# A hybrid decoder layer on one core: the last expert item written out of the loop, w_down read by column blocks, and high-half products first

**Profile.** How to read it: one execution, slowest core, us unless ns; L and a number is a source line. 1 busy time by engine, 2 the same in 40 slices (tenths; PEclk the granted TensorE clock), 3 DMA queues, 4 the chain that set the end, 5 groups by cost and what they waited for, 6 DMA issues and landing times.

```text
span 1670.3 us, 23344 instructions
## 1 busy us (share of the span) xinstructions
PE 1379.6 (83%) x8519; PEld 792.3 (47%) x8520; DVE 908.9 (54%) x1783; ACT 524.9 (31%) x800; POOL 43.4 (3%) x62
## 2 busy tenths in 40 slices
PE   6999999999989999788677776777777777767675
PEld 5788887777877888522222222222222222222221
DVE  3789887378746655345344443534454544435354
ACT  5554454465544434112121121212121212212122
POOL 5000000000000011000000000000000000000000
PEclk9999999999999999789888898888999988989888
DMA  8743665655654656599999999999959999999994
GB/s 235 161 158 99 183 191 169 187 163 143 198 177 176 223 180 252 206 389 428 431 428 428 428 430 428 428 427 431 428 244 429 427 428 431 428 428 429 430 427 208
DMA packets 101917, 522.61 MB, mean 313 GB/s; under 512 B 19792, under 2 KB 24224, under 8 KB 76912
## 3 DMA queue, kind: packets, MB, share of 16 engines
q1 hardware_dynamic: 100176, 519.12, 79.2%
q0 software_dynamic: 1264, 1.83, 0.5%
q10 hardware_dynamic: 432, 1.06, 0.2%
HBM read 515.42 MB, written 2.10 MB: 310 GB/s over the span
## 4 chain that ended last, share of the span: by engine, by line
PE 51%; DMA 36%; DVE 6%; ACT 3%; issue 2%; SPq 1%; PEldq 0%; POOL 0%; DVEq 0%; ACTq 0%
DMA ring<-in_expert_w_down 35%; PE pb L1523 16%; PE pb L1670 11%; PE pb L1854 11%; PE pb L1868 3%; PE pb L1869 2%; PE pb L1820 2%; DVE ring_r L862 1%; PE pb L1558 1%; PE pb L1786 1%; ACT ring_r L499 1%; ACT r L631 1%; PE pb L1567 1%; SPq L455 1%; PE pb L1655 0%
## 5 line engine op out<-in xcount | busy, mean ns | idle before, releaser
L1523 PE MATMUL pb<-ring_r,ht_r 128*128 128x512 f32 x1024 | 328.0, 402 | 6.2 <-DVE ring_r L862 4.9
L1854 PE MATMUL pb<-r,z 128*32 128x512 f32 x528 | 182.8, 805 | 126.4 <-DMA ring<-in_expert_w_down 124.5
L1425 DVE TENSOR_TENSOR ypk_r<-pb,z_r 128x512 fp32r<-128x512 f32 x132 | 91.3, 692 | 256.3 <-ACT z_r L757 256.3
L1523 PEld LDWEIGHTS pb<-ring_r,ht_r 128*128 128x128 f32 x1024 | 191.5, 191 | 49.3 <-issue 7.8
L757 ACT ACTIVATE z_r<-pb 128x512 fp32r<-128x512 f32 x132 | 78.9, 598 | 374.2 <-PE pb L1854 374.2
L862 DVE TENSOR_TENSOR ring_r<-ring,ring_r 128x1024 fp32r<-128x1024 f32 x128 | 155.4, 1223 | 63.1 <-ACT ring_r L499 59.4
L499 ACT ACTIVATE ring_r<-ring 128x1024 fp32r<-128x1024 f32 x128 | 134.6, 1058 | 163.2 <-PE pb L1523 139.3
L1854 PE MATMUL pb<-ring,z 128*32 128x512 f32 x528 | 182.7, 807 | 0.0
L1432 DVE TENSOR_TENSOR xa<-xa,pb 128x512 f32<-128x512 f32 x264 | 169.4, 681 | 8.0 <-PE pb L1869 7.5
L1868 PE MATMUL pb<-z_r,ht_r 128*128 128x512 f32 x264 | 130.3, 494 | 29.8 <-DVE xa L1432 17.9
L1868 PEld LDWEIGHTS pb<-z_r,ht_r 128*128 128x128 f32 x264 | 54.1, 205 | 170.8 <-DVE xa L1432 112.5
(11 more groups left out here) (347 smaller groups left out, 1864.5 us busy)
## 6 DMA issues: line engine op xcount, KB each, us to landing
ring<-in_w_in SPq DMA_DIRECT2D x128, 512.0 KB, 3.7
s<-in_expert_w_gate SPq DMA_DIRECT2D x32, 2048.0 KB, 19.5
ring<-in_expert_w_gate SPq DMA_DIRECT2D x32, 2048.0 KB, 22.7
ring<-in_expert_w_up SPq DMA_DIRECT2D x32, 2048.0 KB, 23.5
r<-in_expert_w_up SPq DMA_DIRECT2D x32, 2048.0 KB, 26.7
r<-in_expert_w_down SPq DMA_DIRECT2D x32, 2048.0 KB, 15.9
ring<-in_expert_w_down SPq DMA_DIRECT2D x32, 2048.0 KB, 20.3
ring<-in_w_out SPq DMA_DIRECT2D x8, 2048.0 KB, 8.0
```

Source lines behind the costliest of these rows:

```text
L1425: v.tensor_tensor(ys_lo[:, n], pb[5 + n % 2][:], ys_hi[:, n].bitcast(F32), ALU.subtract).then_inc(S["dn_lo"], 1)
L1523: ins = pe.matmul(pb[b0 + t][:], x_, w_[:, kk, :], start=(kt == 0 and j == 0), stop=(kt == KT - 1 and j == 2))
L1854: ins = pe.matmul(pb[5 + n % 2][32 * k:32 * k + 32, :], aTe[:, k, :], wv[:, n * BLK:(n + 1) * BLK], start=True, stop=True)
```

**Timings so far.**

| | before |
|---|---|
| median of 3 runs | 1671.62 us |
| the profiled execution | 1672.07 us |
| its span in the profile | 1670.3 us |
| mean granted clock of TensorE in it | 0.921 of full speed |
| TensorE busy | 1379.6 us (83%) |
| VectorE busy | 908.9 us (54%) |
| ScalarE busy | 524.9 us (31%) |
| GpSimd busy | 43.4 us (3%) |
| HBM read, written | 515.42 MB, 2.10 MB |

**Reference program.**

```python
h = rms_norm(x, norm1_w);  z = h @ w_in                      # w_in 2048 x 8192
y_ssm  = s5_branch(z[:, :1024], ...)                         # scan, GELU, GLU
y_attn = diff_attention(q, k, v, ...)                        # 8 heads, two maps each
merged = sigmoid(g_ssm) * (y_ssm @ w_proj_ssm) + sigmoid(g_attn) * (y_attn @ w_proj_attn)
x = x + merged @ w_out
h2 = rms_norm(x, norm2_w)
# 32 experts of 2048 -> 512 -> 2048; each token takes one group and two experts of it
x = x + sum(gate * ((silu(h2 @ w_gate[e]) * (h2 @ w_up[e])) @ w_down[e]))
out = rms_norm(x, final_norm_w)
```

**Change tried.**

- In the products with w_in and with the other dense weights TensorE waits for the high half, runs the products that need it (high x high, low x high), then waits for the low half and runs the third product. The number of matmuls stays.
- The last item is taken out of the loop. It doesn't gather for an item after it. Its w_down, where it is a new expert, is read in eight DMAs, four blocks of 512 columns for each of the two k halves, and each block of the down product waits for its own columns.
- In the last item the squares of the final norm stand between and behind ScalarE's copies of the down product. GpSimd multiplies the first three column blocks by the norm weights as soon as they are squared; then ScalarE scales these 1536 columns of the first 128 tokens and VectorE those of the other 128, and VectorE does both factors for the last block. Four DMAs write the output, as (768 KB, 768 KB, 256 KB, 256 KB) in place of 4 x 512 KB.
- In the loop, the semaphores that hand chunks back and that release the copies of gate and up are now set by the matmuls themselves; before, TensorE's queue waited for its own matmuls and then set a second semaphore.

```diff
-                    sp.wait_ge(S["out_ok"], 2 * t + c + 1)
-                    sp.dma_start(out_d[:, t, c * W:(c + 1) * W], x_t[:, t, c * W:(c + 1) * W]).then_inc(S["out_in"], 16)
+            n_last = sp.value_load(tab_n[:, 1:2], min_val=MINI - 1, max_val=MAXI - 1)
+            def slot_back(i, c):
+                sp.wait_ge(S[("gate_used", "up_used", "down_used")[c // 2]], i * 2 + c % 2 - 1)
+
+            with sp.Fori(1, n_last) as i:
+                new = sp.value_load(tab_new[:, bass.ds(i, 1)], min_val=0, max_val=1)
+                with sp.If(new > 0):
+                    e = sp.value_load(tab_e[:, bass.ds(i, 1)], min_val=0, max_val=NE - 1)
+                    for c, (src, kind) in enumerate(expert_chunks(bass.ds(e, 1))):
+                        slot_back(i, c)
+                        fill(c, src, kind)
+            i = n_last
+            prior = sp.value_load(tab_n[:, 2:3], min_val=MINI - 2, max_val=MAXI - 2)
+            new = sp.value_load(tab_new[:, bass.ds(i, 1)], min_val=0, max_val=1)
+            with sp.If(new > 0):
+                e = sp.value_load(tab_e[:, bass.ds(i, 1)], min_val=0, max_val=NE - 1)
+                for c, (src, kind) in enumerate(expert_chunks(bass.ds(e, 1))):
+                    sp.wait_ge(S[("gate_used", "up_used", "down_used")[c // 2]], prior * 2 + c % 2 + 1)
+                    if c < 4:
+                        fill(c, src, kind)
+                w = a["expert_w_down"][0, bass.ds(e, 1)].rearrange("e (p k) n -> p (e k) n", k=FK)
+                for n in range(4):
+                    for h in range(2):
+                        s_ = EXP_SLOT[4 + h]
+                        dst = slot(s_).rearrange("p (k n) -> p k n", k=2)
+                        sp.dma_start(dst[:, :, n * BLK:(n + 1) * BLK],
+                                     w[:, 2 * h:2 * h + 2, n * BLK:(n + 1) * BLK]).then_inc(S[f"col{n}_in"] if n else full[s_], 16)
+            for n in range(1, 4):
+                sp.sem_inc(S[f"col{n}_in"], 1)
+            head, tail = slice(0, 3 * BLK), slice(3 * BLK, D)
+            sp.wait_ge(S["fx_ok"], 1)
+            sp.dma_start(out_d[:, 0, head], x_t[:, 0, head]).then_inc(S["out_in"], 16)
+            for m, (t, cols) in enumerate(((1, head), (0, tail), (1, tail))):
+                sp.wait_ge(S["out_ok"], m + 1)
+                sp.dma_start(out_d[:, t, cols], x_t[:, t, cols]).then_inc(S["out_in"], 16)
             sp.wait_ge(S["out_in"], 16 * 2 * TT)
...
-            act.activation(sge[:, 0:1], ident[:, 0:1], ACT.Sqrt)
-            for n in range(4):
+            i = n_last
+
+            def final_squares(n):
                 act.wait_ge(S["sc_free"], n_items * 8 + 2 * n + 1)
                 for t in range(TT):
                     cols = slice(n * BLK, (n + 1) * BLK)
                     act.activation(h2[:, t, cols], x_t[:, t, cols], ACT.Square, accum_out=sq8[:, t, n:n + 1]).then_inc(S["fss_done"], 1)
+
...
+            act.activation(sge, pb[4][:, 0:P], ACT.Sigmoid).then_inc(S["sig_ok"], 1)
+            act.activation(ang[:, 16:17], ident[:, 0:1], ACT.Sqrt)
+            act.wait_ge(S["sc_ps"], i * 8 + 1)
+            for n in range(4):
+                act.wait_ge(S["dn_ps"], i * 4 + n + 1)
+                act.activation(ys_hi[:, n], pb[5 + n % 2][:], ACT.Copy).then_inc(S["dn_hi"], 1)
+                if n >= 2:
+                    final_squares(n - 2)
+            final_squares(2)
+            final_squares(3)
             act.wait_ge(S["froot_done"], 1)
             act.activation(ss[:, 4:6], ss[:, 2:4], ACT.Sqrt).then_inc(S["fss_done"], 1)
+            act.wait_ge(S["frstd_ok"], 1)
+            act.wait_ge(S["xw_ok"], 5)
+            act.activation(x_t[:, 0, 0:3 * BLK], x_t[:, 0, 0:3 * BLK], ACT.Copy, scale=ss[:, 6:7]).then_inc(S["fx_ok"], 1)
 
 
...
+            for n in range(3):
+                cols = slice(n * BLK, (n + 1) * BLK)
+                for t in range(TT):
+                    pool.wait_ge(S["fss_done"], 2 * n + t + 1)
+                    pool.tensor_tensor(x_t[:, t, cols], x_t[:, t, cols], bcw[:, cols], ALU.mult).then_inc(S["xw_ok"], 1)
...
-            steps(v.reciprocal(ss[:, 6:8], ss[:, 4:6]))
+            v.reciprocal(ss[:, 6:8], ss[:, 4:6]).then_inc(S["frstd_ok"], 1)
+            v.wait_ge(S["frstd_ok"], 1)
+            v.wait_ge(S["xw_ok"], 6)
+            head, tail = slice(0, 3 * BLK), slice(3 * BLK, D)
+            v.tensor_scalar(x_t[:, 1, head], x_t[:, 1, head], ss[:, 7:8], None, ALU.mult).then_inc(S["out_ok"], 1)
             v.wait_ge(S["fw_in"], 16)
             for t in range(TT):
-                for c in range(2):
-                    xo = x_t[:, t, c * W:(c + 1) * W]
-                    v.scalar_tensor_tensor(xo, xo, ss[:, 6 + t:7 + t], bcw[:, c * W:(c + 1) * W],
-                                           ALU.mult, ALU.mult).then_inc(S["out_ok"], 1)
+                v.scalar_tensor_tensor(x_t[:, t, tail], x_t[:, t, tail], ss[:, 6 + t:7 + t], bcw[:, tail],
+                                       ALU.mult, ALU.mult).then_inc(S["out_ok"], 1)
+
...
-                pe.wait_ge(S["wlo_ok"], p + 1)
+                pe.wait_ge(S["whi_ok"], p + 1)
                 w_hi = ring_r[:, hi_piece(p)].rearrange("p (k n) -> p k n", k=PK)
                 w_lo = ring_r[:, raw_piece(p)].rearrange("p (k n) -> p k n", k=PK)
-                for kk in range(PK):
-                    kt = PK * (p % (2 * PPC)) + kk
-                    for t in range(TT):
-                        x_hi = ht_r[:, kt * T + t * P:kt * T + (t + 1) * P]
-                        x_lo = hT_lo[kt][:, t * P:(t + 1) * P]
-                        for j, (x_, w_) in enumerate(((x_hi, w_hi), (x_hi, w_lo), (x_lo, w_hi))):
-                            ins = pe.matmul(pb[b0 + t][:], x_, w_[:, kk, :], start=(kt == 0 and j == 0),
-                                            stop=(kt == KT - 1 and j == 2))
-                        if kt == KT - 1:
-                            ins.then_inc(S["blk_ready"], 1)
+                for part in range(2):
+                    if part == 1:
+                        pe.wait_ge(S["wlo_ok"], p + 1)
+                    for kk in range(PK):
+                        kt = PK * (p % (2 * PPC)) + kk
+                        for t in range(TT):
+                            x_hi = ht_r[:, kt * T + t * P:kt * T + (t + 1) * P]
+                            x_lo = hT_lo[kt][:, t * P:(t + 1) * P]
+                            if part == 0:
+                                pe.matmul(pb[b0 + t][:], x_hi, w_hi[:, kk, :], start=(kt == 0), stop=False)
+                                pe.matmul(pb[b0 + t][:], x_lo, w_hi[:, kk, :], start=False, stop=False)
+                            else:
+                                ins = pe.matmul(pb[b0 + t][:], x_hi, w_lo[:, kk, :], start=False, stop=(kt == KT - 1))
+                                if kt == KT - 1:
+                                    ins.then_inc(S["blk_ready"], 1)
                 if kt < KT - 1:
                     ins.then_inc(S["piece_used"], 1)
...
-                pe.wait_ge(S["lo_ok"], hc + 1)
+                pe.wait_ge(S["hi_ok"], hc + 1)
                 w_hi = r45_r[:, hi_slot(hc)].rearrange("p (k n) -> p k n", k=HK)
...
+                for part in range(2):
+                    if part == 1:
+                        pe.wait_ge(S["lo_ok"], hc + 1)
+                    for kk in range(HK):
+                        for t in range(TT):
+                            x_hi = hi[:, kt0 + kk, t * P:(t + 1) * P]
+                            x_lo = low_[kt0 + kk][:, t * P:(t + 1) * P]
+                            if part == 0:
+                                pe.matmul(pb[b0 + t][:], x_hi, w_hi[:, kk, :], start=(first and kk == 0), stop=False)
+                                pe.matmul(pb[b0 + t][:], x_lo, w_hi[:, kk, :], start=False, stop=False)
+                            else:
+                                ins = pe.matmul(pb[b0 + t][:], x_hi, w_lo[:, kk, :], start=False, stop=(last and kk == HK - 1))
...
+            def project(part, i, loads):
+                pe.wait_ge(S[("gate_sb", "up_sb")[part]], i + 1)
+                for c in range(2):
+                    s_ = EXP_SLOT[2 * part + c]
+                    pe.wait_ge(full[s_], loads * 16 + 16 * FILLS[s_])
+                    wv = chunk3(s_)
+                    for kk in range(CH):
+                        kt = c * CH + kk
+                        g_ = kt % 4
+                        ins = pe.matmul(pb[2 + part][32 * g_:32 * g_ + 32, :], xT[:, kt % 4, kt // 4, :], wv[:, kk, :],
+                                        start=(kt < 4), stop=(kt >= KT - 4))
+                    ins.then_inc(S[("gate_used", "up_used")[part]], 1)
...
+            def down(n, i, loads, fresh):
+                if n == 0:
+                    pe.wait_ge(S["at_ok"], i + 1)
+                    for s_ in (EXP_SLOT[4], EXP_SLOT[5]):
+                        pe.wait_ge(full[s_], loads * 16 + 16 * FILLS[s_])
+                if n and fresh is not None:
```

(149 more changed lines are left out.)

17 lines of the change are left out of this document (11 added, 6 removed).

**Outcome.** Faster: a run takes 0.53% less time than it did.

| | before | changed |
|---|---|---|
| median (5 runs each) | 1671.62 us | 1661.78 us |
| lowest to highest | 1669.47 to 1673.21 | 1659.4 to 1664.44 |
| the profiled execution, its span | 1672.07, 1670.3 us | 1659.4, 1657.7 us |

The ratio is 0.9947, 95% interval 0.9936 to 0.9958: faster by half a per cent, 9.8 us by the medians.

The account below looks back on a forecast made before the run. The prediction took TensorE to bound the dense part and the weight stream (DMA share 0.99, 420 GB/s) the expert part. Its terms, 6 us dense, 2 us loop and 7 us end, summed to 15 us: 1657 us, range 1649 to 1667 us.

Parts of the forecast that it names:

- Dense part: Dense products: high products first hide TensorE's waits for low halves, mainly at the start of the projections; 6 us saved.
- late ones: Dense part: a few late pieces of w_in, counted in the 6 us beside the start of the projections.
- Loop: Expert loop: TensorE's own 1.05 us wait after a projection goes, counting only where the stream pauses; 2 us saved.
- Down product by blocks: End: the down product starts at once instead of waiting 4.50 us for all of w_down; about 4 us saved.
- Squares: End: the final norm's squares, queued behind the adds, are spread out and end about 2 us earlier.
- Final multiply: End: 4.87 us becomes about 2 us on VectorE and ScalarE; the 2.10 MB write leaves 1 us gain.
- The rival: Four troubles together: 8 us more at the end than forecast, nothing from dense part or loop; about 1673 us.
- GpSimd in the way of the root: Rival's part at the final norm: GpSimd's six multiplies end after the root and hold up both scalings.
- dense waits hidden already in the projections: Rival's part in the dense stretch: the dense waits turn out to be hidden already, so nothing is gained there.
- narrow rows that land late: Rival's part in the last item: the narrow 2 KB rows of w_down's column blocks run slower than the stream.
- late code: Rival's part at the last item: its written-out code loads late.

**Why the prediction was right in its range and missed in its terms.**

The forecast was 1657 us, range 1649 to 1667 us, faster with a chance of 0.92. Measured were 1661.78 us: faster, inside the range, with two thirds of the forecast gain (9.8 of 15 us).

**The main cause of the outcome** is in two places of about the same size. With w_in's high products first, TensorE starts its earliest pieces before their low halves are made: before, it waited 4.6 us in all for low halves in the first 100 us, now 2.8 us for one high half, and the matmuls of the first piece came to full speed sooner. All five traces of kernels with this order in w_in have GpSimd's copy at 79.66 to 80.22 us; all three without it at 84.00 to 84.34 us: 4.3 us, in the first 80 us of the kernel. The dense order alone brought the ratio to 0.9954. The other place is the last item: with its w_down by column blocks the wait of 4.50 us for the whole matrix is gone, and reading it whole again cost 4.0 us of the kernel's time (estimated from the two intervals, 1.3 to 6.7 us). Behind both stands a stream of weights that runs at about 428 GB/s from the router on, apart from its pauses, so that only its start and what follows its end can move.

Point by point:

- **Dense part, forecast 6 us, about 4 of it at the start of the projections.** This step failed. The low halves of 2.2 us that the chain of waits showed there were read as waits of a product. With the new order in these halves alone the kernel's ratio was 1.0005 (0.9995 to 1.0015). TensorE waited there for turned activations, 7.4 us before and 7.7 us after; VectorE makes their low part in a fixed order with the weights' halves. The gain came from w_in, 4.3 us where some 2 us had been counted, and from its first pieces, not from late ones (past 100 us the kernel before waits 0.3 us for a low half of w_in). Two errors partly cancelled, which is luck.
- **Loop, forecast 2 us.** This step failed too. The 1.05 us are idle time of the weight loads; TensorE's products stood still for 0.18 us of it, as its lines show, before and after:

```profile
1631.98 0.41 PE L1828 MATMUL pb<-ident,ht 128*128 128x128 f32 x2 [0.18 <-PE pb L1820]
```

```profile
1624.77 0.44 PE L1930 MATMUL pb<-ident,ht 128*128 128x128 f32 x2
```

From the router on that is 5.8 us in 33 waits before and none after. One item where the stream pauses has a period of 23.6 us in place of 23.9 us. But from the first gather to the item at 1285 us the kernels with the old loop took 588.1 to 589.9 us and those with the new one 588.1 to 589.7 us, so no gain of the loop is clear of the scatter. The chunks of w_down are handed back as before, behind a wait of TensorE for its own matmuls, as the diff shows.
- **Down product by blocks, forecast 4 us.** Borne out: 4.0 us with w_down whole again, within 1.3 to 6.7 us. In the profiled execution it was 6.0 us: the down product ran at 0.62 us a matmul in place of 1.07, with no idle time of 4.50 us ahead of it. That is not assured: in the kernel with the old multiply the same blocks were there, and the granted clock was 0.50 from 1638 to 1643 us all the same.
- **Squares, forecast 2 us.** 1.6 us: they end 1.4 us behind the last add in place of 3.0 us.
- **Final multiply, forecast 1 us won.** This term has the wrong sign. The new ending loses 1.9 to 2.0 us by the traces: 11.2 us from the last square to the end, with the old multiply 9.3 us (and by the ratios 3.8 us, with intervals that just touch). The prediction saw rightly that the write would eat the gain of 2.5 us. It didn't see that four equal writes of 2.10 MB in all take 7.0 us from the first issue, with the longer multiply or the shorter one, so that the first issue counts, and that it would come later: GpSimd's six multiplies (1.24 us each) still ran when VectorE wanted its small operation, which took 1.02 us in place of 0.17, and the first scaled piece is 1536 columns (1.57 us) where it was 1024 (1.22 us). Cutting the writes unevenly (768, 768, 256, 256 KB) added 0.7 us, as one execution with four equal writes shows.
- **The rival.** Of its four parts two came in part (GpSimd in the way of the root, dense waits hidden already in the projections). The others (narrow rows that land late, late code) cost nothing that shows: ahead of the last block of w_down TensorE's products did not stand still, and its weight loads did for 0.36 us, as they did before the block ahead of it. TensorE began the last item after 1.32 us of idle time that nothing in the profile explains (before, 0.69 us), but it then waited 1.88 us for w_up, so this was hidden; whether late code lies behind it no run shows.

The terms as measured, 4.3 + 4.0 + 1.6 - 1.9 with nothing for the loop, sum to 8.0 us; the kernels' ratio says 8.9 us (7.0 to 10.7 us) and the medians 9.8 us. The last three make 3.7 us, and the kernel with everything but the new order of the dense products gained 3.8 us. The first is less sure: the new order alone gained 7.7 us by its ratio (5.0 to 10.2 us) and 6.3 us by the medians, where the traces show 4.3 us; what makes the difference is open.

On GpSimd's part: the kernels with GpSimd's multiplies show VectorE's 128x2 tensor_scalar at 1.00 to 1.02 us, ending with GpSimd's work (1647.82 us, GpSimd until 1647.80 us); without them it takes 0.17 us. The reduction just before it, beside GpSimd too, kept its 0.16 us. The Trainium skill, "GPSIMD Engine Reference", section 1 (Specifications), says that GpSimd's interfaces to SBUF are shared with VectorE, with contention for VectorE's instructions in a 2-port mode or with two SBUF inputs. These numbers agree with contention for some instructions and not for others; which mode the slow one ran in no run shows.

**What to carry to other kernels.**

A line in the chain of waits says which instruction the next one stood behind, not which data it needed; before an order of products is costed, look who sat idle and until what (here transposes, not products). Where a kernel ends in writes that take their own time (here 7.0 us from the first issue), a shorter multiply ahead of them gains nothing by itself, and the time of the first write is what to bring forward. Compare single traces stretch by stretch from a common point: here two executions of the same dense code were 4 us apart.

**What the runs showed of the hardware that had not been expected.**

The granted clock of TensorE dips in the middle of dense work, and differs so from one execution to another. The changed kernel and the one with the old final multiply both reach GpSimd's copy at 79.66 us and have the same dense code. Their first run of 32 small products in the scan stage starts at 96.40 and 96.37 us; the fourth starts 2.8 us apart (156.46 and 159.27 us), and the first gather 4.1 us (695.71 and 699.85 us). The windows view (stretch, busy us and count of TensorE, its weight loads, VectorE, ScalarE and GpSimd, then granted clock, DMA share, GB/s), first of the changed kernel:

```profile
100.00:160.00 60.00, 59.95 (x385) 53.29 (x384) 57.17 (x118) 28.61 (x42) 0.00 (x0) 1.00 0.36 106
140.00:150.00 10.00, 10.00 (x66) 8.95 (x65) 9.52 (x25) 4.71 (x7) 0.00 (x0) 1.00 0.19 55
```

Of the kernel with the old final multiply:

```profile
100.00:160.00 60.00, 60.00 (x361) 52.97 (x360) 55.68 (x117) 28.22 (x41) 0.00 (x0) 0.94 0.33 97
```

Of the kernel with w_down in two DMAs, where the dip is deepest:

```profile
140.00:150.00 10.00, 10.00 (x50) 8.84 (x51) 9.52 (x24) 2.68 (x4) 0.00 (x0) 0.68 0.18 54
```

With TensorE shown busy throughout, the clock was between its two levels of 1.2 and 2.4 GHz on the average of the stretch, and 50 instructions went through where 66 did at full clock. Of the seven other traces none had 1.00 in the stretch from 100 to 160 us (0.94 to 0.97). So the changed kernel's profiled execution owes, against the one it is compared with here, 2.8 to 4.1 us of its span to a clock that held, which fits its place 2.4 us under the median. What makes the clock dip at one place in one execution and not in the next no run shows.

At the other side of a wait the clock is plainer: in the kernel before, after 4.50 us of idle the down product's matmuls took 1.07 us, in the changed kernel, without the idle time, 0.62 us. The Trainium skill, "TensorE: Matmul & The Clock Gate", section "What's actually happening", has it that "the default state is throttled, and activity releases the throttle"; the trace agrees with that at this place. A wait of that length is not needed, though: with the old final multiply TensorE had waited 2.00 and 1.10 us and then ran at a granted clock of 0.50 from 1638 to 1643 us, and the changed kernel, after waits of 1.88 and 1.10 us at the same places, ran at a granted clock of 1.00 from 1634 to 1640 us.
